# First steps of a two-layer recurrent and attention encoder: weights in strips in order of use, activation tiles normed singly, preparation moved into the steps

## What was changed

- The first layer's input weights come in 16 strips of 128 output channels (w_in_a), laid out by the host so that each is 128 rows of 4 KB, and the gate weights in four such strips. WinX and WG strips are issued in the order in which the steps use them, one of them at once, the others when the third activation tile has landed. The WinG strips are issued in steps 12 to 26, and eight pieces of WoutA in steps 28 to 42; before, each was one load in step 8 and step 20.
- The first three tiles are squared, rooted, inverted and scaled one by one. Their transposed stores are issued ahead of the loads of the next three tiles.
- The norm's gain vector is loaded as one row and spread over the partitions by two matmuls with a column of ones into GP; ScalarE copies it to GAIN in step 1. Before, it was loaded spread, and copied to GP.
- The exponentials for EAB are made on ScalarE in steps 4 to 11, two heads and both halves at a time, straight into EAB, and the products with the mask on GpSimd in steps 9, 11, 13 and 15. Before, both were done ahead of step 0.
- The squares, roots and scales of blocks 1 and 2 have other steps (tables SSQ_AT and the others). Squares of tiles 0 to 5 go to EAB as a scratch area.

```diff
@@ -40,6 +40,19 @@
 S_PRO, S_IT = 94, {95: 0, 97: 1, 100: 2}
 
 
+SSQ_AT, ROOT_AT, NORM_AT, TURN_AT, XSL_AT = {}, {}, {}, {}, {}
+for _k in range(1, NBLK):
+    _r = {1: 3, 2: 10}.get(_k, 8 * (_k - 1))
+    _n = 1 if _k < 3 else 2
+    ROOT_AT[_r] = _k
+    for _i in range(3):
+        SSQ_AT[_r - 2 + _i] = 3 * _k + _i
+        NORM_AT[_r + _n + _i] = 3 * _k + _i
+        TURN_AT[_r + (_n if _k < 3 else 4) + _i] = 3 * _k + _i
+        if _k + 1 < NBLK:
+            XSL_AT[_r + (_n if _k < 3 else 3) + _i] = 3 * (_k + 1) + _i
+
+
 def width(k):
     return TLAST if k == NBLK - 1 else W
 
...
@@ -99,10 +112,10 @@
     EAB = sb("EAB", [128, 2, N_HEADS, 128], BF16)
     Wkv = sb("Wkv", [128, NCH, 256], BF16)
     e0 = ExitStack()
-    ETMP = [sb("ETMP%d" % i, [128, D], st=e0) for i in range(4)]
-    DISTM = sb("DISTM", [128, 512], st=e0)
     IDF = sb("IDF", [128, 128], st=e0)
     PVR = sb("PVR", [128, 128], st=e0)
+    GROW = sb("GROW", [1, D], st=e0)
+    ONE = sb("ONE", [1, 128], st=e0)
     e0.close()
     WinB = sb("WinB", [128, NCH, 2 * D], BF16)
 
...
@@ -261,18 +280,18 @@
             e.dma_start(out=dst, in_=job(j)).then_inc(s_bst[j % 2], 16)
 
         load_xs(0)
-        e.dma_start(out=GAIN[:, :], in_=anorm.partition_broadcast(128)).then_inc(s_gain, 16)
+        e.dma_start(out=GROW[:, :], in_=anorm.unsqueeze(0)).then_inc(s_gain, 16)
         load_xs(1)
         load_xs(2)
         e.dma_start(out=PVR[:120, :], in_=pvec).then_inc(s_pv, 16)
         e.dma_start(out=IDF[:, :], in_=ident).then_inc(s_pv, 16)
+        turn_x(0)
+        turn_x(1)
+        turn_x(2)
+        load_xs(3)
+        load_xs(4)
+        load_xs(5)
         e.dma_start(out=DISTM[:, :], in_=distm).then_inc(s_dist, 16)
-        turn_x(0)
-        load_xs(3)
-        turn_x(1)
-        load_xs(4)
-        turn_x(2)
-        load_xs(5)
         e.dma_start(out=GK[:, :], in_=knorm.partition_broadcast(128)).then_inc(s_const, 16)
         e.dma_start(out=GQ8[:, :], in_=qnorm.partition_broadcast(128)).then_inc(s_const, 16)
         e.dma_start(out=SINKE[:, :], in_=sinks.partition_broadcast(128)).then_inc(s_const, 16)
@@ -348,10 +367,10 @@
 
         for s in range(NSTEP):
             k, c = divmod(s, 8)
-            if 3 <= c <= 5 and k + 2 < NBLK:
-                load_xs(3 * (k + 2) + c - 3)
-            if 4 <= c <= 6 and k + 1 < NBLK:
-                turn_x(3 * (k + 1) + c - 4)
+            if s in XSL_AT:
+                load_xs(XSL_AT[s])
+            if s in TURN_AT:
+                turn_x(TURN_AT[s])
             if s % 3 == 0 and 3 <= s < 3 + 3 * NJOB:
                 load_job(s // 3 - 1)
...
@@ -386,6 +405,10 @@
 
     def pe():
         e = nc.tensor
+        e.wait_ge(s_one, 1)
+        e.wait_ge(s_gain, 16)
+        e.matmul(GP[:, 0:512], ONE[0:1, :], GROW[0:1, 0:512], start=True, stop=True)
+        e.matmul(GP[:, 512:D], ONE[0:1, :], GROW[0:1, 512:D], start=True, stop=True).then_inc(s_gp, 1)
         e.wait_ge(s_pv, 16 * NPV)
         e.transpose(PW[:, 0:120], PVR[:120, :], IDF[:120, :120]).then_inc(s_pset, 1)
...
@@ -498,18 +521,16 @@
             k, c = divmod(s, 8)
             if s < NG:
                 n = width(k)
-                if k == 0 and c % 2 == 0:
-                    e.wait_ge(s_wx[c // 2], 16)
+                if k == 0:
+                    e.wait_ge(s_wx[c], 16)
                 if c == 0:
                     for i in range(3):
                         e.wait_ge(s_xnt[i], 16 * (k + 1))
                     e.wait_ge(s_hist, k + 1)
                 if s >= NXP:
                     e.wait_ge(s_cv, 3 * (s - NXP + 1))
-                if s == 0:
-                    e.wait_ge(s_pvt, 1)
                 for kc in range(NCH):
-                    ins = e.matmul(XP[s % NXP][:, 0:n + 3], WinX[:, kc, c * 128:(c + 1) * 128],
+                    ins = e.matmul(XP[s % NXP][:, 0:n + 3], WinX[:, c, kc, :],
                                    XNT[k % 2][:, kc, X0 - 3:X0 + n], start=(kc == 0), stop=(kc == NCH - 1))
                 ins.then_inc(s_x, 1)
             j = s - K_PG
@@ -517,12 +538,13 @@
                 kj, cj = divmod(j, 8)
                 n = width(kj)
                 if j == G0:
-                    e.wait_ge(s_wgb, 16)
                     e.wait_ge(s_nrm, NGP)
+                if kj == FULL0:
+                    e.wait_ge(s_wgb[cj], 16)
                 if j - G0 >= 2:
                     e.wait_ge(s_sg, j - G0 - 1)
                 for kc in range(NCH):
-                    ins = e.matmul(PG[j % 2][:, 0:n], WinG[:, kc, cj * 128:(cj + 1) * 128], XNT[kj % 2][:, kc, X0:X0 + n],
+                    ins = e.matmul(PG[j % 2][:, 0:n], WinG[:, cj, kc, :], XNT[kj % 2][:, kc, X0:X0 + n],
                                    start=(kc == 0), stop=(kc == NCH - 1))
                 ins.then_inc(s_gb, 1)
...
                 w = 2 * m + f
                 n, off = (NS, SAMPC) if m == NV - 1 else (128, 128 * i)
                 if w == 0:
-                    e.wait_ge(s_wouta, 16)
+                    e.wait_ge(s_wouta, 16 * NCH)
                     e.wait_ge(s_ti, G0)
                 e.wait_ge(s_hg, 8 * (kt - FULL0) + 8)
                 e.wait_ge(s_x1, w)
...
@@ -545,17 +567,19 @@
                 kj, cj = divmod(j, 8)
                 n = width(kj)
                 p = cj // 2
-                if j == 0:
-                    e.wait_ge(s_wg, 32)
+                if kj == 0 and cj % 2 == 0:
+                    e.wait_ge(s_wg[p], 16)
+                if j == 1:
+                    e.wait_ge(s_pvt, 1)
                 e.wait_ge(s_xcb, 8 * kj + 2 * p + 2)
                 e.wait_ge(s_ea, j)
                 for kc in range(2):
-                    ins = e.matmul(GR[:, 0:n], WG[:, 0, 2 * p + kc, (cj % 2) * 128:(cj % 2) * 128 + 128],
+                    ins = e.matmul(GR[:, 0:n], WG[:, p, 0, kc, (cj % 2) * 128:(cj % 2) * 128 + 128],
                                    XCb[:, (8 * kj + 2 * p + kc) % NXC, 0:n], start=(kc == 0), stop=(kc == 1))
                 ins.then_inc(s_r, 1)
                 e.wait_ge(s_ti, j - 1 if 1 <= j < G0 else j)
                 for kc in range(2):
-                    ins = e.matmul(gi_bank(j)[:, 0:n], WG[:, 1, 2 * p + kc, (cj % 2) * 128:(cj % 2) * 128 + 128],
+                    ins = e.matmul(gi_bank(j)[:, 0:n], WG[:, p, 1, kc, (cj % 2) * 128:(cj % 2) * 128 + 128],
                                    XCb[:, (8 * kj + 2 * p + kc) % NXC, 0:n], start=(kc == 0), stop=(kc == 1))
...
@@ -570,40 +594,38 @@
         def ssq(q):
             n = NS if sample_tile(q) else 128
             e.wait_ge(s_xsl[q % 3], 16 * (q // 3 + 1))
+            junk = XNK[0][:n, :]
             if q >= 3:
-                e.wait_ge(s_rt3, q // 3)
+                e.wait_ge(s_rt3, q // 3 + 2)
+            if q < 6:
+                junk = EAB[:, 0, 0:8, :].rearrange("p h t -> p (h t)")
+            else:
                 e.wait_ge(s_xnt[0], 16 * (q // 3))
             e.wait_ge(s_ss, q)
-            e.activation(XNK[0][:n, :], XS[q % 3][:n, :], AF.Square,
+            e.activation(junk, XS[q % 3][:n, :], AF.Square,
                          accum_out=SS[:n, q % 3:q % 3 + 1]).then_inc(s_ss, 1)
 
+        def root1(q):
+            e.activation(SM[:, q:q + 1], SS[:, q:q + 1], AF.Sqrt, bias=CONSTS[:, 0:1],
+                         scale=1.0 / D)._wait_ge(s_ss, q + 1).then_inc(s_rt3, 1)
+
         def root3(m):
-            if m >= 1:
-                e.wait_ge(s_rs, m)
+            e.wait_ge(s_rs, m + 2)
             e.activation(SM[:, :], SS[:, :], AF.Sqrt, bias=CONSTS[:, 0:1],
                          scale=1.0 / D)._wait_ge(s_ss, 3 * m + 3).then_inc(s_rt3, 1)
 
+        def decay(h):
+            slope = float(2.0 ** (-8.0 * (h + 1) / N_HEADS))
+            ins = e.activation(EAB[:, :, h, :], DISTM[:, 0:256].rearrange("p (a q) -> p a q", a=2), AF.Exp, scale=-slope)
+            if h % 8 == 7:
+                ins.then_inc(s_eab, 1)
+
         e.wait_ge(s_dset, 4)
-        ssq(0)
-        ssq(1)
-        ssq(2)
-        root3(0)
-        e.wait_ge(s_gain, 16)
-        e.activation(GP[:, 0:512], GAIN[:, 0:512], AF.Copy)
-        e.activation(GP[:, 512:D], GAIN[:, 512:D], AF.Copy).then_inc(s_gp, 1)
+        for q in range(3):
+            ssq(q)
+            root1(q)
         e.activation(SMALL[:, 8:16], SMALL[:, 0:8], AF.Exp, scale=-1.0)._wait_ge(s_lam, 1).then_inc(s_laexp, 1)
-        e.wait_ge(s_dist, 16)
-        for q in range(2):
-            for h8 in range(2):
-                g = 2 * q + h8
-                for h in range(8):
-                    slope = float(2.0 ** (-8.0 * (8 * h8 + h + 1) / N_HEADS))
-                    ins = e.activation(v3(ETMP[g])[:, h, :], DISTM[:, 128 * q:128 * q + 128], AF.Exp, scale=-slope)
-                ins.then_inc(s_eab, 1)
-        ssq(3)
-        ssq(4)
-        ssq(5)
-        e.wait_ge(s_prep, 1)
+        e.wait_ge(s_pvt, 1)
 
         def ssb(v):
             e.wait_ge(s_x1l[v % NX1], 16 * (v // NX1 + 1))
@@ -683,10 +705,18 @@
 
         for s in range(NSTEP):
```

(125 more changed lines are left out.)

## The computation

```python
# x_prompt (4, 4096, 1024), x_sample (8, 16, 1024), D_MODEL = D_RNN = 1024
def a_layer(x, conv_hist, h0, norm_g, w_in, conv_w, conv_b, wa, ba, wx, bx, lam, w_out):
    u = rms_norm(x, norm_g) @ w_in                       # (T, 2048)
    xb, gate = u[..., :D_RNN], u[..., D_RNN:]
    xc, conv_new = causal_conv(xb, conv_hist, conv_w, conv_b)     # width 4
    r = sigmoid(blocks4(xc) @ wa + ba); i = sigmoid(blocks4(xc) @ wx + bx)
    log_a = 8.0 * r * log_sigmoid(lam); a = exp(log_a)
    b = sqrt(-expm1(2.0 * log_a)) * (i * xc)
    h = scan(h[t] = a[t] * h[t-1] + b[t])
    return x + (h * silu(gate)) @ w_out, conv_new, h[-1]

# then, on x = the output of a_layer:
#   k, v = shared_kv(x)                                  # 2 heads of 64, k normed
#   q, gate = rms_norm(x) @ b_w_in                       # 16 heads of 64, q normed
#   o = softmax(q k^T - slope_h * |distance|, with a sink) v over a window of 192 keys
#   y = x + (o * silu(gate)) @ b_w_out
```

## The kernel as it stood

| | |
|---|---|
| median of 3 runs | 847.78 us (844.13 to 850.66) |
| the profiled execution | 851.22 us |
| its span on the slowest core (core 6) | 850.2 us |
| other cores' spans | 834.7 to 849.7 us |
| busy, share of the span | TensorE 73%, VectorE 71%, ScalarE 64%, GpSimd 53% |
| first WinX matmul (L512) starts | 42.93 us |
| DMA traffic, first 43 us | 182 GB/s |
| HBM traffic over the span | 98 GB/s |
| chain that ended last, by engine | PE 32%, issue 17%, ACT 16%, DVE 13%, DMA 12%, POOL 6% |

### Its profile

One profiled execution on the slowest core, in us unless ns is written; L12 is line 12 of the kernel. 1 busy time (PEld: TensorE's weight loads), 2 busy tenths in 40 slices (PEclk: granted clock), 3 DMA queues, 4 the chain that ended last, 5 costly groups with the idle time before them and its releaser, 6 DMA issues.

```text
span 850.2 us, 13663 instructions; the slowest of 8 cores (834.7 to 850.2 us)
## 1 busy us (share of the span) xinstructions
PE 621.2 (73%) x3727; PEld 332.7 (39%) x3777; DVE 602.6 (71%) x1184; ACT 547.5 (64%) x836; POOL 447.4 (53%) x419
## 2 busy tenths in 40 slices
PE   0076573675768699999888248679999999899664
PEld 0033231332334355555554023335555555555332
DVE  2678976699998999999876214447756677788643
ACT  3468876698988869797666324536576656675530
POOL 2415756387886777777656200324454554455551
PEclk9998877788799999999998669678888889999967
DMA  9947919163361345434122434864445465653321
GB/s 174 185 110 147 208 56 174 61 187 98 89 160 63 100 152 159 148 92 127 70 105 78 148 105 109 148 103 96 128 108 129 100 128 102 133 106 94 70 62 41
DMA packets 128801, 98.88 MB, mean 116 GB/s; under 512 B 102367, under 2 KB 110327, under 8 KB 128727
## 3 DMA queue, kind: packets, MB, share of 16 engines
q1 hardware_dynamic: 119367, 88.57, 41.9%
q0 software_dynamic: 9360, 9.44, 8.0%
HBM read 64.80 MB, written 18.19 MB: 98 GB/s over the span
## 4 chain that ended last, share of the span: by engine, by line
PE 32%; issue 17%; ACT 16%; DVE 13%; DMA 12%; POOL 6%; SPq 3%; DVEq 0%; ACTq 0%; POOLq 0%
PE P L432 10%; PE P L439 7%; DMA XNT<-XNK 5%; PE PW L540 4%; PE XP L512 4%; DVE TI L929 4%; PE PS L412 2%; DVE TI L950 2%; DMA X<-x1d 2%; DMA QNT<-QN 2%; ACT TI L699 2%; ACT PE L646 2%; ACT LA L720 2%; ACT A L727 2%; POOL TI L1092 2%
## 5 line engine op out<-in xcount | busy, mean ns | idle before, releaser
L1050 POOL TENSOR_TENSOR PTT<-PE,EAB 128x1024 bf16<-128x1024 f32 x68 | 145.2, 2136 | 153.0 <-ACT PE L646 152.9
L929 DVE SCALAR_TENSOR_TENSOR TI<-XP,PVT,TI 128x384 f32<-128x384 f32 (+1 forms) x264 | 153.1, 596 | 41.8 <-ACT TI L699 40.1
L512 PE MATMUL XP<-XNT,WinX 128*128 128x387 bf16 (+1 forms) x704 | 147.5, 360 | 48.3 <-DMA XNT<-XNK 42.9
L432 PE MATMUL P<-WinB,X1T 128*128 128x512 bf16 x526 | 141.6, 418 | 4.8 <-DVE X L851 2.9
L646 ACT ACTIVATE PE<-PS,MNEG 128x1024 f32<-128x1024 f32 x68 | 75.3, 1107 | 95.4 <-PE PS L412 94.4
L512 PEld LDWEIGHTS XP<-XNT,WinX 128*128 128x128 bf16 x704 | 75.2, 108 | 109.4 <-issue 74.9
L1092 POOL TENSOR_TENSOR TI<-A,TI 128x384 f32<-128x384 f32 (+1 forms) x88 | 98.2, 1115 | 30.6 <-ACT A L727 30.4
L950 DVE TENSOR_TENSOR_SCAN TI<-LA,HC,TI 128x384 f32<-128x384 f32 (+1 forms) x88 | 90.7, 1030 | 11.0 <-POOL TI L1092 10.9
L1082 POOL TENSOR_TENSOR A<-LA 128x384 f32<-128x384 f32 (+1 forms) x88 | 97.2, 1105 | 0.0
L540 PE MATMUL PW<-WoutA,HG 128*128 128x512 bf16 (+1 forms) x273 | 69.5, 399 | 29.3 <-POOL HG L1075 21.0
L553 PE MATMUL GR<-XCb,WG 128*128 128x384 bf16 (+1 forms) x176 | 48.6, 362 | 57.9 <-ACT LA L720 40.6
(11 more groups left out here) (127 smaller groups left out, 1062.1 us busy)
## 6 DMA issues: line engine op xcount, KB each, us to landing
XS<-xt SPq DMA_DIRECT2D x32, 512.0 KB, 3.9
x1d<-XR SPq DMA_DIRECT2D x18, 512.0 KB, 2.7
X<-x1d SPq DMA_DIRECT2D x18, 512.0 KB, 5.0
XR<-xt SPq DMA_DIRECT2D x17, 512.0 KB, 3.7
BST<-w_in_b SPq DMA_DIRECT2D x16, 512.0 KB, 4.9
yp<-X SPq DMA_DIRECT2D x16, 512.0 KB, 2.7
WinX<-w_in_a POOLq DMA_DIRECT2D x4, 512.0 KB, 28.6
WinG<-w_in_a POOLq DMA_DIRECT2D x1, 2048.0 KB, 16.9
```

Source lines behind the costliest of these rows:

```text
L432: ins = e.matmul(P[:, half * 512:(half + 1) * 512], v3(X1T[f % 3])[:, kc, :], WinB[:, kc, c0 + half * 512:c0 + (half + 1) * 512], start=(k ...
L512: ins = e.matmul(XP[s % NXP][:, 0:n + 3], WinX[:, kc, c * 128:(c + 1) * 128], XNT[k % 2][:, kc, X0 - 3:X0 + n], start=(kc == 0), stop=(kc ...
L929: e.scalar_tensor_tensor(TI[:, s % NTI, 0:n], XP[s % NXP][:, t:t + n], PVT[:, 8 * t + c:8 * t + c + 1], TI[:, s % NTI, 0:n], ALU.mult, ALU ...
L1050: e.tensor_tensor(PTT[st % 2][:, :].rearrange("p (b j q) -> p b j q", b=2, j=4), PX[st % 2][:, :].rearrange("p (b j q) -> p b j q", b=2, j=4),
```

## Measured

The edit cost 0.71% of the run time.

| | before | after |
|---|---|---|
| median | 846.69 us | 854.2 us |
| ratio to before | 1 | 1.0071, 95% interval 1.0046 to 1.0097 |
| the profiled execution | 851.22 us, span 850.2 (core 6) | 851.06 us, span 850.0 (core 1) |
| busy PE, DVE, ACT, POOL | 73, 71, 64, 53% | 71, 72, 64, 53% |

The change makes the kernel 0.7% slower, some 6 us; the ratio leaves out executions in which some cores ran at a lower clock, which the medians include.

What follows compares the result with a forecast made beforehand. The prediction took the kernel's first third to be bound by a ring of waits between the engines and, at two places, by DMA. It summed 847.8 - 13.5 - 10 + 7 + 2 = 833 us, between 819 and 846.

Steps and rivals of the forecast that it cites:

- the prediction had 15: Whole kernel: forecast to go from 847.8 to 833 us; faster by over 1% was given a chance of 0.76.
- The start: Ahead of the layer's first matmul: it would start at 29 us instead of 42.93, counted as 13.5 us less.
- the forecast 13: At the start: the third transposed store expected at about 13 us instead of 27; it may still take 15 us.
- an earlier start should carry to the end: From the start to the kernel's end: the earlier start stays, as engines follow one another, less 2 us of DMA waits.
- The 10 us at the output weights: At 136 us: with output weights in eight later pieces, the 15.84 us transposed store takes about 6, 10 us less.
- 2 us for new DMA waits: After the earlier start: 2 us added to the forecast time for new DMA waits.
- the 7 us charged: Steps 4 to 15: 7 us added for all of ScalarE's decay factors (6.47 us) and little of GpSimd's products (9.25 us).
- The strongest way to the other side: Start and steps: queued strips starve transposed stores, moved work delays steps beyond its own time; 850 us, no separate chance given.
- a chance of 0.19: Whole kernel: the chance given to a time within 1% of the kernel before; slower by over 1% had 0.05.
- landing of the strips at 38 us: At the start: strips all queued at 10 us land by about 38 us, from 5.5 MB at 182 GB/s.

## Looking back

### Why the prediction was wrong

**The main cause.** Layer A runs in blocks of eight steps, and the length of its first six blocks is set by a ring: the next block's input tiles are squared and rooted on ScalarE, scaled on VectorE and turned by a DMA (the transposed store) while a block runs, and the next block's first matmul waits for the third of these turned tiles. What the change put on that ring is work in the steps, scales in later steps, and weight strips beside the transposed stores. It made blocks 0, 1, 3, 4 and 5 longer by 26 us in all (6.9 + 7.7 + 2.8 + 6.9 + 1.6; these and the lengths below are medians of the eight cores), against 7.3 us gained at the start and 10.3 in block 2. Two readings of the traces say where. The third scale ended 23.8 us after the begin of block 0 where it had ended after 16.8, and 32.6 us after the begin of block 1 where it had been 23.9. In block 4 it ended 1.3 us later, and the store behind it took 8.9 us instead of 5.3. TensorE's waits for these stores, without the one ahead of the first matmul, went from 18.3 to 23.3 us. With these costs moved elsewhere and the rest of the change kept, the ratio fell from 1.0071 to 0.9886 (0.9850 to 0.9922), with blocks 0 to 4 at 29.4, 34.6, 36.4, 33.1 and 34.0 us in place of 32.6, 44.1, 36.5, 34.7 and 39.1. So it is these costs that turned a gain into a loss; without them the kernel is 10 us faster than before, where the prediction had 15.

**The start: right in sign, half in size.** The first matmul was forecast 13.5 us earlier (at 29 us instead of 42.9); on the slowest cores it started at 36.0, and ScalarE's first step came 7.3 us earlier. The third transposed store was issued at about 15 us, near the forecast 13, but took 19.7 us and not 15. The weight strips stretched it: on one core the first store, issued before all but one of the strips, took 3.7 us (9.41 to 13.13), the second and third, beside eleven strips, 16.3 and 20.1. With all but three of the twelve strips held back until the stores had landed, the third took 7.6.

This is in line with the Trainium skill, page "DMA: Bandwidth & Descriptors", section "Queues, rings and completion order": each DMA engine takes turns between the queues that have work for it, packet by packet. The stores are on one queue and the strips on another, and on that core the strips landed one by one from 17.5 to 34.8 us while the second and third stores were under way.

**The failed step: "an earlier start should carry to the end".** It did not get past block 0. Block 1 begins at 71.0 us before and after, the 7.3 us gone. In block 0 the next block's tiles are scaled in steps 4 to 6 where they had been scaled in steps 2 to 4, and their squares stand in steps 1 to 3 where they had been done ahead of step 0; the prediction's sum had no term for either. Two other things in block 0 turned out to weigh little: VectorE's wait for small constants that land at 44 to 48 us, and ScalarE's decay factors. With the constants' wait moved away block 0 took 32.5 us, with the decay factors moved away 32.7, with both 31.5. In the run with every cost moved, the root and the scales of this block a step earlier among them, it took 29.4. Most strikingly, in a single run with most strips held, the first matmul started at 22.9 us, 13 us earlier than with the change, and block 1 still began at 69.0: there weight strip 2, landing at 37.0, held the steps. In no run did block 1 begin before 69. This fits a start that is bound by the loads of the first 40 us and by the ring behind them, and not by the first matmul alone.

**The 10 us at the output weights: right, but only half the account.** The long store was 15.8 us beside one 2 MB load and is 7 us beside strips; block 2 is 10.3 us shorter. The prediction charged 2 us for new DMA waits. Blocks 3 and 4 alone grew by 9.7: blocks that had no load beside their stores now have strips beside them, issued every second step, and the store that ends block 4 grew from a median of 5.3 to 8.9 us. With whole loads put back the kernel was as slow (1.0074), with blocks 2, 3 and 4 at 46.7, 33.1 and 33.9 us: the strips had mostly divided the cost. With the same strips issued in the first three steps of a block, clear of its stores, the store that ends block 4 took 5.8 us, the block 33.8, and the ratio was 1.0026.

**The added work: the 7 us charged were about right, the rest of what moved was charged nothing.** Decay factors and products put back ahead of the steps brought the ratio from 1.0071 to 1.0002, near 6 us. But blocks 0 and 1 grew by 14.6 us, and of these that run gave back only 1.9. In block 1 ScalarE is busy 35.8 us instead of 29.1 (one more pair of table loads 2.6, decay factors 2.5, two more squares with their read-outs 2.4) and GpSimd 29.3 instead of 22.9 (products 8.5, with less of its other work in the block). The scales of block 2 also stand in steps 11 to 13 instead of 10 to 12, which the prediction did not look at: put back with their squares and root, block 1 took 39.0 us instead of 44.1, while block 0, into which two of the squares moved, grew by 1.8.

**The clock** is not the main cause. It was granted at 0.82 in block 0 where it had been 0.93 (medians of the cores), yet TensorE's matmuls were busy 17.9 us there instead of 17.8, and 23.1 instead of 21.9 in block 1. Only in block 5 is the difference (24.3 instead of 22.4, at 0.84 instead of 0.90) as large as what the block grew by, 1.6 us; what lengthened that block was not tested.

The strongest way to the other side, named in the prediction with 850 us, was the right one in kind: strips stretch the stores, and the steps are delayed by more than the work's own time. 850 us lies within 1% of the kernel before, and so does the measured ratio, to which the prediction gave a chance of 0.19. Its landing of the strips at 38 us came near the 34.6 measured partly by luck. It divided 5.5 MB of fp32 weights by 182 GB/s, a rate in which the profile counts a strip at 256 KB as it is written, eleven of them at 2.9 MB; on that footing they would have taken 16 us, and they took 22.

**Left open.** Block 6 grew by 3 to 4.7 us in the three runs with strips issued in steps 48 to 51. There VectorE's three scales took 6.2 us together instead of 3.9, beside four issues of GpSimd of 0.60 us each; whether the issues are the cause was not tested. Nor were the squares, the root and the later scales of block 0 moved one by one, so that its 6.9 us are not divided between them.

### What to carry to other kernels

In a software pipeline with a feedback ring (next tile scaled and turned while this block runs), put a time on each block's begin before and after, and on the end of the last scale in it, not on the first matmul: a gain counts only where the next block begins earlier. Work that moves out of an idle start goes into a ring with no idle left, and so does work that only changes its step. Undo the costs one by one and then all together, and add them up: here the single moves came to 0.0123 of the time and all of them to 0.0170, which the intervals do not tell apart. Spreading one large load over many small ones spreads its contention with it; place the pieces where no transposed store is in flight, which here made the store at the end of block 4 5.8 us long instead of 8.9.

### What the runs showed of the hardware that was not expected

- A transposed store of a 128x1024 bf16 tile took 3.7 us ahead of the weight strips, 5.5 to 9.5 us at the ends of blocks with strips issued every second step, 15 to 18 beside one whole 2 MB load, and, as the third of the start with eleven strips queued, 18.5 to 20.9 us in the changed kernel.
- The issue of such a store can itself hold SyncE. In the chain of the changed kernel, the issue of the third store of the start took 13.0 us (14.90 to 27.90); the issue of one at 55.89 us took 1.27. All that SyncE issues behind it, the small constants among them, starts as much later.
- Small VectorE operations can be held until a GpSimd operation ends. The 128x8 products and sums of the preparation take 0.17 us each; four of them beside GpSimd's products of 2.13 us took about 2. From the run with the products ahead of step 0, core 0, first VectorE, then GpSimd:

```profile
18.19 0.17 DVE L838 TENSOR_SCALAR SMALL<-SMALL 128x8 f32<-128x8 f32 x1
18.46 1.94 DVE L837 TENSOR_TENSOR SMALL<-SMALL 128x8 f32<-128x8 f32 x1
...
20.79 2.06 DVE L837 TENSOR_TENSOR SMALL<-SMALL 128x8 f32<-128x8 f32 x1
```

```profile
18.26 2.13 POOL L1075 TENSOR_TENSOR EAB<-EAB,DISTM 128x1024 bf16<-128x1024 bf16 x1 [0.53 <-ACT EAB L619]
```

  The Trainium skill, page "SBUF — State Buffer", section "SBUF: two separate sides", states that VectorE and GpSimd share a pair of ports as an exclusive lock, held for a whole instruction; these rows agree: the operation that begins at 18.46 ends at 20.40, and GpSimd's at 20.39.
- A switch of ScalarE's table costs 1.28 us and nothing beside it: in the run with the constants' wait in step 20 the root starts 0.01 us after the load ends, and the load begins 0.02 us after the exponential ends. The Trainium skill, page "ScalarE: Activation LUTs", section "What ACT_TABLE_LOAD costs", gives 1283 ns for the load, as here, and 1380 ns for a drain beside it, which these rows do not show; the measurement decides.
